# Two-block layer on one core: reordered front, output product in halves, modulation groups in the waits, last norm by chunks

## The diff under test

In the weight stream the output weights come in pairs ahead of the modulation groups: out 0 and 1, groups 4 and 5, out 2 and 3, groups 6 to 11. Both parts of the attention's scores are made together, with their own `top`, `negative` and `total`, and the convolution fills in between. Groups 4 and 5 are multiplied after the k sums. The output product is cut into a half over the attention's chunks (4 to 7) and a half over the convolution's (0 to 3), with groups 7 to 9 between, and groups 10 and 11 after the sums of the new x. The expert loads take another order. The split that follows an embedding, and the last norm, go chunk by chunk: the squares of the last norm are summed on TensorE with no GpSimd additions, the chunks are transposed before the norm's factor is known, and the factor is applied when PSUM is read.

```diff
-    for j, groups in ((0, range(4, 8)), (2, range(8, 12))):
-        ada(groups)
+    for j, groups in ((0, range(4, 6)), (2, range(6, 12))):
         columns(("out", j), "w_out", j * CW)
         columns(("out", j + 1), "w_out", (j + 1) * CW)
+        ada(groups)
...
 def load_experts(L):
-    for e in range(EXPERTS):
-        for part in range(3):
-            if e < 4 and part == 0:
-                L.wait_ge(w_used.sem, w_used.at(E["out", max(e, 1)]))
...
+    parts_ = [(e, part) for part in (1, 2, 0) for e in range(2)]
+    parts_ += [(e, part) for e in range(2, EXPERTS) for part in range(3)]
+    for e, part in parts_:
+        p, b = e // 2, e % 4
+        if e < 4 and part == 0:
+            L.wait_ge(ada_used.sem, ada_used.at(first_unit - 4 + e))
+        if e < 4:
+            L.wait_ge(w_used.sem, w_used.at(E["out", max(e, 1)]))
...
 # TensorE, from the k sums on
-            conv_chunk(0)
+            next_ada(4)
+            next_ada(5)
...
-                if j % 2 == 0:
-                    conv_sum(j // 2)
-                else:
-                    conv_chunk(1 + j // 2)
+                if j == 1:
+                    ada_columns(4)
+                    ada_columns(5)
+                    conv_chunk(0)
+            conv_sum(0)
+            conv_chunk(1)
...
             scores(0)
+            scores(1)
+            conv_sum(1)
+            conv_chunk(2)
+            turn_probabilities(0)
             conv_sum(2)
-            T_.wait_ge(attn.act.sem, attn.act.at(("conv", 2)))
-            next_ada(4)
-            turn_probabilities(0)
-            scores(1)
-            ada_columns(4)
             conv_chunk(3)
+            turn_probabilities(1)
             conv_sum(3)
-            ada_group(5, 5)
-            next_ada(6)
...
-            next_ada(7)
+            next_ada(6)
...
-            next_ada(8)
-            spread_root(mix, "conv", 6)
-            for g in range(9, 12):
-                next_ada(g)
-            ada_columns(11)
+            output_half(0, range(KC, KD))
+            spread_root(mix, "conv", 0)
+            output_half(1, range(KC, KD))
+            next_ada(7)
+            output_half(2, range(KC, KD))
+            output_half(3, range(KC, KD))
+            ada_columns(7)
+            next_ada(8)
+            next_ada(9)
+            ada_columns(8)
+            output_half(0, range(KC))
+            ada_columns(9)
+            output_half(1, range(KC))
...
-            two_column_products(("out", 0), ("out", 1), 1, 2, wait_y, (4, 5, 6, 7, 0, 1, 2, 3))
-            column_product(("out", 2), 3)
-            column_product(("out", 3), 4)
+            output_half(2, range(KC))
+            output_half(3, range(KC))
...
             sums_of_chunks(mix, "x", 2)
+            ada_group(10, 4)
+            ada_group(11, 3)
+            ada_columns(10, 4)
+            ada_columns(11, 4)
...
 # TensorE, the last norm
-            T_.wait_ge(st.pool.sem, st.pool.at(("x", KD - 1)))
-            sums_of_squares(st, "x", 0)
-            spread_root(st, "x", 0)
-            T_.wait_ge(st.dve.sem, st.dve.at(("y", KD - 1)))
...
+            for k in range(KD):
+                T_.wait_ge(st.dve.sem, st.dve.at(("y", k)))
+                half = k // 4
+                for t in range(TT):
+                    last = T_.transpose(bank[2 * half + t][:, k % 4 * P:(k % 4 + 1) * P],
+                                        normed[:, k, t * P:(t + 1) * P], ident)
+                if k % 4 == 3:
+                    last.then_inc(st.pe.sem, st.pe.up(("y", half)))
+                T_.wait_ge(st.act.sem, st.act.at(("x", "sq", k)))
+                for t in range(TT):
+                    last = T_.matmul(bank[4][:, t:t + 1],
+                                     dense_squares[:, k, t * P:(t + 1) * P], ones[:, 0:1],
+                                     start=k == 0 and t == 0, stop=k == KD - 1,
+                                     skip_group_check=True)
+            last.then_inc(st.pe.sem, st.pe.up(("x", "sum")))
...
 # ScalarE, attention
+            exponentials(0, s0)
+            copy_conv(1)
+            exponentials(1, s1)
+            copy_parts(2)
+            copy_probabilities(0)
             copy_conv(2)
-            copy_ada(4, 5)
-            exponentials(0, s0)
-            copy_probabilities(0)
             copy_parts(3)
-            exponentials(1, s1)
+            copy_probabilities(1)
             copy_conv(3)
```

More of the change, by code:

```diff
@@ L336, in build @@
             [P, 2, P])
-        top, negative, total = small[:, 48:56], small[:, 56:64], small[:, 64:72]
+        top, negative, total = ([x[:, 8 * n:8 * n + 8] for x in (small[:, 48:72], vec[:, 2, 0:24])]
+                                for n in range(3))
         pt = p_t.rearrange("p (b h t) -> p b h t", b=3, h=HEADS)
@@ L473, in sync_program @@
                             ).then_inc(raw_in[i % N_RAW].sem, raw_in[i % N_RAW].up(i, 16))
[L474 to L478, removed]
+            for t, half in ((0, 0), (1, 0), (0, 1), (1, 1)):
+                who = tail.act if t == 0 else tail.dve
+                L.wait_ge(who.sem, who.at(("y", t, half)))
+                L.dma_start(out[t * P:(t + 1) * P, half * 512:(half + 1) * 512],
+                            y_tok[:, t, half * 512:(half + 1) * 512]).then_inc(
+                    out_done.sem, out_done.up((t, half), 16))
+            L.wait_ge(out_done.sem, 16 * 2 * TT)
         def tensor_program(T_):
@@ L490, in await_split, with column_product @@
                 T_.wait_ge(lo_made.sem, lo_made.at(i))
-            def column_product(key, b, width=CW, chunks=KD, wait_x=None):
+            def column_product(key, b, width=CW, chunks=KD, wait_x=None, halfway=None):
                 i = E[key]
@@ L504, in column_product @@
                                         (a_hi[:, k, :], a_lo[:, k, :]), k == 0, k == chunks - 1)
+                    if halfway and m0 == 0:
+                        halfway()
                     m0 += m
@@ L584, in ada_group, with ada_columns @@
                     last.then_inc(ada_used.sem, ada_used.up(i))
-            def ada_columns(g):
+            def ada_columns(g, b=7):
                 T_.wait_ge(ada_copied.sem, ada_copied.at(g))
                 for m in range(4):
-                    last = T_.matmul(bank[7][:, 4 * g + m:4 * g + m + 1],
+                    last = T_.matmul(bank[b][:, 4 * g + m:4 * g + m + 1],
                                      ada_rows[:, g % 2, m * P:(m + 1) * P],
@@ L715, in next_ada @@
             def next_ada(g):
-                if g > 4:
-                    ada_columns(g - 1)
-                ada_group(g, 5)
+                if g > 5:
+                    T_.wait_ge(ada_copied.sem, ada_copied.at(g - 2))
+                ada_group(g, 5 + g % 2)
             T_.wait_ge(attn.act.sem, attn.act.at(("k", 1)))
@@ L819, in tensor_program @@
                 last.then_inc(attn.pe.sem, attn.pe.up(("y", j)))
-            next_ada(7)
+            next_ada(6)
             T_.wait_ge(mix.pool.sem, mix.pool.at(("conv", KC - 1)))
             for t in range(TT):
-                last = T_.matmul(bank[6][:, t:t + 1], conv_squares[:, 0, t * P:(t + 1) * P],
+                last = T_.matmul(bank[0][:, t:t + 1], conv_squares[:, 0, t * P:(t + 1) * P],
                                  ones[:, 0:1], start=True, stop=True)
             last.then_inc(mix.pe.sem, mix.pe.up(("conv", "sum")))
-            next_ada(8)
-            spread_root(mix, "conv", 6)
-            for g in range(9, 12):
-                next_ada(g)
-            ada_columns(11)
+            ada_columns(6)
+            outs = [E["out", j] for j in range(4)]
+            def output_half(j, chunks):
+                wh, wl = split_view(outs[j])
+                if chunks[0] == KC:
+                    await_split(outs[j])
+                for k in chunks:
+                    who = attn.dve if k >= KC else mix.dve
+                    T_.wait_ge(who.sem, who.at(("y_lo", k)))
+                    for m in range(2):
+                        last = product3(pair(1 + j)[:, m, :], (wh[:, k, m * P:(m + 1) * P],
+                                                               wl[:, k, m * P:(m + 1) * P]),
+                                        (a_hi[:, k, :], a_lo[:, k, :]), k == KC and m == 0,
[9 more added lines that the diff above has]
+            ada_columns(7)
+            next_ada(8)
+            next_ada(9)
[3 more added lines that the diff above has]
+            output_half(1, range(KC))
             T_.wait_ge(mix.dve.sem, mix.dve.at("mod"))
@@ L1057, in embedding @@
                 sums_of_squares(st, "x", 3)
-                column_product((name, "gate", 2), 2)
-                spread_root(st, "x", 3)
+                column_product((name, "gate", 2), 2, halfway=lambda: spread_root(st, "x", 3))
                 T_.wait_ge(st.dve.sem, st.dve.at(("x", "rstd")))
@@ L1189, in ahead @@
             def ahead(key):
-                last = E["out", 3]
+                last = E["gate23"]
```

(133 more changed lines are left out.)

72 lines of the change are left out of this document (30 added, 42 removed).

## What the kernel has to compute

```python
mod = jax.nn.silu(c) @ w_ada + b_ada            # 1024 -> 6 * 1024
sh_a, sc_a, g_a, sh_f, sc_f, g_f = jnp.split(mod, 6, axis=-1)
h = rms_norm(x, norm_mix) * (1 + sc_a[:, None]) + sh_a[:, None]
proj = h @ w_in
...
y_conv = conv_group(conv_val, conv_gate, conv_w, conv_b, conv_ln_g, conv_ln_b)
y_attn = mla_group(c_q, c_kv, k_rope, cos, sin, ...)
mixed = jnp.concatenate([y_conv, y_attn], axis=-1) @ w_out
x = x + g_a[:, None] * mixed
h2 = rms_norm(x, norm_ffn) * (1 + sc_f[:, None]) + sh_f[:, None]
y = hier_moe(h2.reshape(b * s, d), ...)         # 32 experts, top 2
x = x + g_f[:, None] * y
...
# second block, for each of two layers, after its last feed-forward
gate = jax.nn.sigmoid(rms_norm_2(h, ple_norm[i]) @ ple_w_gate[i])
h = h + gate * (p[i].astype(h.dtype) @ ple_w_proj[i])
# and at the very end
return rms_norm_2(h, final_norm)
```

## The kernel as it stood

| what | value |
|---|---|
| median of 3 runs | 1547.29 us (1544.18 to 1550.97) |
| the profiled execution's own time | 1540.61 us |
| its span | 1539.0 us |
| mean granted TensorE clock | 0.94 |
| TensorE busy | 1405.3 us, 91% |
| VectorE, ScalarE, GpSimd busy | 60%, 44%, 8% |

### Profiler output for the unedited kernel

One profiled execution on the slowest core, in us unless ns is written; L12 is line 12 of the kernel. 1 busy time (PEld: TensorE's weight loads), 2 busy tenths in 40 slices (PEclk: granted clock), 3 DMA queues, 4 the chain that ended last, 5 costly groups with the idle time before them and its releaser, 6 DMA issues.

```text
span 1539.0 us, 23297 instructions
## 1 busy us (share of the span) xinstructions
PE 1405.3 (91%) x9593; PEld 1123.2 (73%) x9593; DVE 916.2 (60%) x1482; ACT 670.7 (44%) x995; POOL 126.1 (8%) x142
## 2 busy tenths in 40 slices
PE   5798689799999999999997899998899998999995
PEld 2775449444444478888997788888788887888884
DVE  3524323532223278876878788765788767788653
ACT  2432342111111255554477455554455555555542
POOL 1001121011111110001000100010100014000001
PEclk7888768799999999999998999999899999999997
DMA  7440365699999655555623455454355454455520
GB/s 291 161 164 28 140 282 212 265 407 413 407 397 386 273 219 192 192 179 204 267 83 110 151 199 198 165 198 166 123 193 194 164 216 148 164 196 200 186 100 28
DMA packets 48749, 317.79 MB, mean 206 GB/s; under 512 B 9923, under 2 KB 9924, under 8 KB 11396
## 3 DMA queue, kind: packets, MB, share of 16 engines
q1 hardware_dynamic: 42464, 307.12, 52.6%
q0 software_dynamic: 4704, 4.58, 1.0%
q10 hardware_dynamic: 1476, 4.61, 0.8%
HBM read 359.26 MB, written 1.05 MB: 234 GB/s over the span
## 4 chain that ended last, share of the span: by engine, by line
PE 78%; DVE 8%; ACT 6%; DMA 5%; issue 2%; POOL 1%; ACTq 0%; POOLq 0%; DVEq 0%; SPq 0%
PE psum L511 32%; PE psum L512 16%; PE psum L911 7%; DMA arena<-in_experts_gate_up,index_i 3%; PE psum L484 3%; PE psum L485 3%; PE psum L486 3%; DVE w_lo L1655 2%; PE psum L943 2%; PE psum L702 2%; PE psum L893 2%; DMA raw<-in_stream 1%; PE psum L581 1%; ACT w_hi L1186 1%; PE psum L956 1%
## 5 line engine op out<-in xcount | busy, mean ns | idle before, releaser
L511 PE MATMUL psum<-a_both,w_hi 128*128 128x512 f32 x1408 | 503.8, 402 | 9.8 <-DVE a_both L1702 9.8
L1655 DVE TENSOR_TENSOR w_lo<-raw,w_hi 128x2048 fp32r<-128x2048 f32 x168 | 381.9, 2286 | 128.4 <-ACT w_hi L1186 128.4
L512 PE MATMUL psum<-a_both,w_lo 128*128 128x256 f32 x1408 | 397.6, 282 | 0.0
L1186 ACT ACTIVATE w_hi<-raw 128x2048 fp32r<-128x2048 f32 x168 | 317.0, 1901 | 37.3 <-PE psum L486 34.0
L511 PEld LDWEIGHTS psum<-a_both,w_hi 128*128 128x128 f32 x1408 | 267.0, 190 | 76.7 <-issue 11.3
L512 PEld LDWEIGHTS psum<-a_both,w_lo 128*128 128x128 f32 x1408 | 268.8, 191 | 0.1
L511 PE MATMUL psum<-h_all,w_hi 128*128 128x512 f32 x704 | 244.6, 392 | 0.0
L512 PE MATMUL psum<-h_all,w_lo 128*128 128x256 f32 x704 | 197.1, 280 | 0.0
L484 PE MATMUL psum<-a_both,w_hi 128*128 128x256 f32 (+1 forms) x560 | 164.2, 293 | 26.8 <-DVE a_both L1702 10.0
L485 PE MATMUL psum<-a_both,w_hi 128*128 128x256 f32 (+1 forms) x560 | 162.0, 289 | 0.0
L486 PE MATMUL psum<-a_both,w_lo 128*128 128x256 f32 (+1 forms) x560 | 161.7, 289 | 0.0
(11 more groups left out here) (347 smaller groups left out, 1688.1 us busy)
## 6 DMA issues: line engine op xcount, KB each, us to landing
raw<-in_stream SPq DMA_DIRECT2D x191, 1024.0 KB, 4.8
expert_w<-in_experts_gate_up SPq DMA_DIRECT2D x64, 1024.0 KB, 10.7
expert_w<-in_experts_down SPq DMA_DIRECT2D x32, 1024.0 KB, 12.7
arena<-in_bands ACTq DMA_DIRECT2D x1, 3840.0 KB, 13.7
expert_w<-in_taps SPq DMA_DIRECT2D x1, 2048.0 KB, 8.2
arena<-in_x SPq DMA_DIRECT2D x1, 1024.0 KB, 6.2
out<-arena SPq DMA_DIRECT2D x2, 512.0 KB, 2.6
raw<-in_stream SPq DMA_DIRECT2D x1, 768.0 KB, 6.0
```

The costliest lines, as they stand in the source:

```text
L511: T_.matmul(bank[b][:, :], wh, x, start=first, stop=False, skip_group_check=True)
L512: return T_.matmul(bank[b][:, 0:T], wl, x[:, 0:T], start=False, stop=last, skip_group_check=True)
L1186: S.activation(w_hi[n % N_SPLIT][:, 0:size], raw[i % N_RAW][:, 0:size], ACT.Copy).then_inc(hi_made.sem, hi_made.up(i))
L1655: V.tensor_tensor(w_lo[n][:, 0:size], raw[i % N_RAW][:, 0:size], w_hi[n][:, 0:size].bitcast(F32), ALU.subtract).then_inc(lo_made.sem, lo_m ...
```

## On the chip

The changed kernel takes 1493.76 us (median of 4 runs, 1488.96 to 1497.91) against 1545.9 us before (median of 4). The profiled execution took 1488.96 us, the fastest of the four; its span is 1487.7 us against 1539.0 us, its mean granted clock 0.962 against 0.94.

What follows compares the result with a forecast made beforehand. Where the change acts, TensorE sets the order and waits bound it. Savings of about 20 us in the front, 11 us at the end and 2 us for embedding and spreads gave 1547 - 33 = 1514 us, range 1501 to 1530 us.

Steps and rivals of the forecast that it cites:

- granted clocks of 0.63 to 0.74: TensorE's clocks in three stretches between 150 and 286 us, where 34 of 106 us are idle; no saving assigned.
- the front's idle time: Front: savings of 10, 8 and 4 us in waits, less 2 us for output weight splits, about 20 us.
- 10 us from the 13.5 us for the probabilities: Front, attention: successive softmaxes with convolution in between hide most of the 13.5 us wait for scaled probabilities, saving 10 us.
- 4 us from the 6.4 idle us of the middle stretch: Front, 195 to 230 us: moving modulation groups, three of them between the output halves, saves 4 of 6.4 idle us.
- 8 us from the 9.3 us wait: Front, chain behind the new x: two modulation groups moved into this 9.3 us wait save 8 us.
- 2 us for the first embedding and the halfway spreads: First embedding and halfway spreads: together they give 2 us.
- 11 us: End of the kernel: 14.2 us of waits go, some 3 us remain for squares, root and last read; 11 us saved.
- The 14.2 us of waits: End: waits for GpSimd additions (8.4 us), the factor's spread (2.0 us) and scaled chunks (3.8 us) all go.
- it starts earlier and is otherwise kept: Expert stage behind the front: full of transfers, it starts earlier and is otherwise kept.
- The strongest way to the other side: Experts' first products starve as loads wait for groups 10 and 11: about 1560 us; slower by over 0.5%: 0.02.

Runs made afterwards that it cites:

- the back part of the change alone: Kernel before with only chunked splits and squares after both embeddings, halfway spreads and the chunked last norm, its front untouched: 1524.04 us, ratio 0.9879.

## Looking back

### Why the change brought more than was forecast

**Main cause.** The forecast was 1514 us (1501 to 1530), the kernel takes 1494 us. The direction was right and so was the list of places; the step that failed is the price of an idle microsecond. The forecast summed TensorE's idle time alone and put the gain from its granted clock at nothing; the runs show 17.6 us of it in the front. Of the 51.3 us between the traces 33.7 us lie in the front between the k sums and the experts' first product, and half of those are not idle time at all. TensorE's idle time there fell from 35.8 to 19.6 us, and its busy time for the same matmuls (1627 and 1628 records) from 125.4 to 107.8 us, because its granted clock rose from 0.78 to 0.92. The test was to leave the front as it was and put 46 unused matmuls into its waits: the clock rose to 0.92, TensorE's own work fell to 108.9 us, and the kernel with more work was 0.24% faster (ratio 0.9976, 0.9962 to 0.999). So in this front the clock rises when waits are filled, even with useless work, and it is not a property of the new order.

**The missing term.** The prediction named the granted clocks of 0.63 to 0.74 in its first paragraph and gave them no term. Its rows would have bounded one: busy time times what is missing of the clock (28.1 x 0.26, 28.6 x 0.30 and 15.1 x 0.37) is 21.5 us in three stretches of the front of 45, 35 and 26 us. For the whole front, 125.4 us busy at 0.78 hold about 98 us of work at the full clock, so at most 27 us stood to be won beside the 35.8 us of idle time; 17.6 us were. The Trainium skill, "TensorE: Matmul & The Clock Gate", section "What's actually happening", says that the default is the lower clock and that activity releases it. This case's traces agree: 0.78, and 0.92 with filler and nothing else changed.

**What balanced.** Two terms were too small, the clock in the front (17.6 us against none) and the first embedding (10.7 us against 2), 26.3 us together. Two were too large, the front's idle time (16.1 us against 20) and the end (8.2 us against 11), and the experts took 1.9 us more; this hid 8.6 us of the miss. It is by this luck that the forecast ended only 7 us outside of its range.

**The waits of the front.** The step "10 us from the 13.5 us for the probabilities" was about right: those waits are gone, and from the k sums to the attention's output TensorE is idle for 6.7 us where it was idle for 19.1 us. With the two softmaxes put in turn again, and all else changed, the front is 9.5 us longer in the trace, 6.8 us of it idle time, and the kernel about 7 us slower. But 3.8 us of waits for copies between the convolution's chunks, and one of 7.9 us for the convolution's squares, came in the place of some of it, which the sum did not have. The step "4 us from the 6.4 idle us of the middle stretch" failed for this reason: between the attention's output and the routing products TensorE was idle for 6.0 us before and is idle for 7.9 us after. The idle time saved in the whole front was 16.1 us against a forecast of 20.

**The wait behind the new x.** "8 us from the 9.3 us wait" was close: 6.4 us of it are filled with two modulation groups, at no cost. The stretch is 18.9 us long with them and without them. Put back ahead of the output product, these two groups made the kernel about 13 us slower (ratio to the kernel before 0.9759 where the changed kernel has 0.9677). Their own work is about 6.5 us (two eighths of the 17.3 us of products and 8.7 us of columns of the changed kernel's front). The rest is 2.7 us of waits for the stream, which four groups close together outran, and some 6 us of a clock of 0.76 where the changed kernel has 1.00.

**Half the output product ahead of the convolution's half.** It gives TensorE work while transfers and the norm of the convolution are under way. With groups 7 to 9 all ahead of it the kernel took 1494.7 us, as much as the changed one, though the trace showed that stretch 4.7 us longer. What this detail is worth is not settled.

**The first embedding.** "2 us for the first embedding and the halfway spreads" was the term that was most wrong by proportion: it is 10.7 us. The trace before had two waits there, of 4.0 and 5.4 us, for the norm's factor and for the first chunks of the next feed-forward, and the forecast's rows have waits of the front and of the end alone. The lead comes all at once: record by record of the products, the changed kernel is ahead by 31.9 us at 1071.7 us and by 43.2 us at 1091.8 us of the kernel before. Over the whole stretch TensorE's idle time fell from 16.4 to 9.0 us and its busy time, for the same work, from 419.2 to 415.9 us. In the 30 us from 1070 us on the granted clock was 0.77; in the 30 us from 1037 us on in the changed kernel, which hold more of the work, it is 1.00. So here too the clock comes on top of the wait, as a third of the gain. With the back part of the change alone, in the old front, the kernel was about 19 us faster (ratio 0.9879, 0.9853 to 0.9905), and this stretch took 424.4 us, so this gain is not borrowed from the front.

**The end.** "11 us" was too much: 8.2 us. The 14.2 us of waits went, and 1.4 us came. But sums and transposes by chunk now stand one after the other on TensorE behind the last of x (from 1476.5 to 1481.4 us, at a mean clock of 0.57), then a root of 1.4 us on VectorE and ScalarE, and a last read of 1.4 us. The forecast allowed 3 us for this; it is 7.7 us, though 3.7 us of transposes stood on this path before as well.

**The experts.** The step "it starts earlier and is otherwise kept" held within the spread of this stage. It took 266.5 us before and 268.4 us after. The strongest way to the other side, that the first loads starve because they wait for groups 10 and 11, did not come about: TensorE waited for the experts' gathered rows for 8.4 us after and 5.6 us before, and for 13.4 us with groups 10 and 11 ahead of the output product. In the three kernels with the old front the stage took 266.5, 267.8 and 270.0 us, in the four with the new one 268.4, 271.6, 272.6 and 274.7 us, one trace each. So the new front and its order of loads may cost this stage some us; no run settles it, and the spread limits what the times of single kernels can resolve.

### What to carry to other kernels

Where TensorE sets the time and its mean granted clock in a stretch is well below full, its waits can be worth more than their idle time, in this front (0.78) twice as much: multiply busy time by the granted clock to get the work at full clock, and count the difference as a second prize beside the idle time. It is an upper bound, of which 17.6 of 27 us were won here. Read this for every stretch that a change touches, small ones too. Work that is needed late and waits for nothing but a transfer, as the modulation groups here, belongs into a wait that no other thing can fill. In a row of four, ahead of the output product, they outran the stream and cost twice their own work.

### What was not expected of the hardware

Useless work can pay. 46 float32 matmuls of 128x128 by 256 columns, 23.1 us of TensorE time, in waits of the front shortened the same 125.4 us of other work by 16.4 us, and the whole kernel by 0.24%. In this case the product of TensorE's busy time and its granted clock was kept to about 1% (97.8 and 99.1 us) over two orders of the same work. And a record without gaps is not yet the full clock: up to the end of the k sums of the kernel before it stood at 0.69, with TensorE recorded as busy for 18.28 of 18.30 us.
